# Second feed-forward output: rows 0 to 15 of g as seven block products, weights loaded in single halves, weight sums shared by VectorE and GpSimd

## The chip, the cores and the metric

The kernel runs on one core of one Trainium2 chip. The metric is device time in microseconds (us); lower is better. TensorE does matrix products into PSUM banks (`ps`), VectorE (DVE) and ScalarE (ACT) do elementwise work, GpSimd (POOL) does elementwise work between SBUF tiles, and SyncE (SP) issues most of the DMA transfers.

## What is computed

One layer for 128 prompt tokens and 512 sample tokens (640 together): feed-forward, token mixer, feed-forward, each with a residual, and a final norm. The change is in the second product of the second feed-forward:

```python
def _swiglu(h, w_in, w_out):
    a, b = jnp.split(h @ w_in, 2, axis=-1)
    return (jax.nn.silu(a) * b) @ w_out
...
    x = x + 0.5 * gt3 * _swiglu(h, w_ffn2_in, w_ffn2_out)
...
    y_prompt = _rmsnorm(xp, norm_final)
    y_sample = _rmsnorm(xs, norm_final)
```

`g = silu(a) * b` has 2816 rows (features) and 640 tokens; `w_ffn2_out` is 2816 x 1024 and is applied to all tokens.

## The kernel before

Every engine has its own hand-written list of instructions; semaphores order them. Precision is kept by splitting each operand into a part `_hi`, rounded to fp32r by ACT, and a rest `_lo = value - hi`, made by DVE; each product is then three matmuls: hi x hi, lo x hi, hi x lo.

The first product of the feed-forward ends in `strassen(1)`: 18 steps of seven products (`product`, L1043), each with 12 matmuls of 320 columns. In each step DVE makes four weight sums (`S_sum`, `S4f`), seven rests (`operand_lo`, L2269) and joins the PSUM results; each finished step makes one 128-row tile of g (`gate_pair`, L2282; `g_made(1, i)`). Steps 17 to 24 also transpose x (`turn_blocks`, L2273), which counts `xt_rdy`.

The second product, the stage that the change rewrites, is `out_rows` (matmuls at L1473) with tokens as rows of the output. There are 22 row tiles of g, 5 token tiles (tile 0 is the prompt) and 2 column halves of 512. A weight unit is a pair of row tiles in one half (128 x 1024, 512 KB): SP loads it into one of two `w_raw` slots (`load_out_rows`, L586), ACT splits it (`split_rows`, L1512), DVE makes the rest (L2109), PE uses it for 5 token tiles x 2 rows x 3 matmuls. The first half runs over all 11 units, then the second half. `halve_hi`/`halve_lo` (L1700, L2330) split g beforehand. After a half, DVE takes each token tile from PSUM, multiplies it by the gate and adds it to the residual `yo` (`residual_rows`, L2955 and L2958), which SP has loaded in 20 transposing transfers (L598); row sums of squares, roots and the final scaling follow, and the output goes out. GpSimd's list ends long before, with the mixer (L3121).

Of the kernel before, what the change touches and what calls it, by code (L numbers as in the profile page):

```python
# [76 lines left out]
UPC = KF // 2  # L77
OB = ((4, 5, 6, 7, 0), (1, 2, 3, 4, 5))
# [3068 lines left out]
```

## Time and profile before

| | us |
|---|---|
| runs (median of 3; lowest, highest) | 1291.76; 1290.07, 1291.81 |
| span of the profiled execution, first to last instruction | 1290.3 |
| TensorE busy in it | 1271.7 (99%) |
| VectorE / ScalarE / GpSimd busy in it | 929.5 / 553.6 / 99.9 |
| mean granted TensorE clock | 0.999 of full speed |

For the profiled execution the profile gives its span and no time of its own; the span lies between the lowest and the median of the timed runs, 1.5 below the median. The second output product starts at about 1134 us of the span and its last matmul at 1283.7, so the stage has about 150 us and what follows it 6.6.

### The profile page before, as it was taken

How to read it: one execution, taken by the hardware profiler on the slowest of the kernel's cores; microseconds unless marked ns; L12 is line 12 of the kernel's file. 1: busy time of each engine (PE TensorE's matmuls, PEld its weight loads, DVE VectorE, ACT ScalarE, POOL GpSimd, SP SyncE). 2: the span in 40 equal slices, each digit the busy share in tenths (PEclk: the TensorE clock that was granted, in tenths of full speed). 3: DMA queues.
4: the chain of work that ended last, by engine and by line, in shares of the span. 5: the costliest groups of instructions: out<-in, count | busy, mean ns of one | idle time of the engine just before them, and what ended most of it. 6: DMA issues, size and time to landing. Idle time of an engine off the chain costs nothing.

```text
span 1290.3 us, 23138 instructions
## 1 busy us (share of the span) xinstructions
PE 1271.7 (99%) x8909; PEld 1221.2 (95%) x8909; DVE 929.5 (72%) x1537; ACT 553.6 (43%) x920; POOL 99.9 (8%) x81
## 2 busy tenths in 40 slices
PE   9999999999999999999999999999999999999998
PEld 7889999999999999999999899999999999988886
DVE  5668877787887864666899867557988877771424
ACT  6514543445532224664433554336544343451223
POOL 0000000000000000002433663000000000000000
PEclk9999999999999999999999999999999999999999
DMA  9771423232476745348864552242243423274222
GB/s 372 296 271 31 117 78 98 69 94 63 142 219 189 217 119 142 89 116 192 246 201 100 146 157 83 66 71 78 66 129 97 142 72 98 65 185 103 71 83 98
DMA packets 238101, 170.02 MB, mean 132 GB/s; under 512 B 46305, under 2 KB 209606, under 8 KB 236998
## 3 DMA queue, kind: packets, MB, share of 16 engines
q1 hardware_dynamic: 234964, 165.51, 43.2%
q0 software_dynamic: 1440, 2.62, 1.5%
q8 instruction: 53, 0.87, 0.3%
q10 hardware_dynamic: 1618, 0.81, 0.2%
q14 instruction: 26, 0.21, 0.1%
HBM read 154.32 MB, written 19.83 MB: 135 GB/s over the span
## 4 chain that ended last, share of the span: by engine, by line
PE 80%; DVE 8%; DMA 5%; issue 3%; ACT 2%; POOL 2%; SPq 0%; POOLq 0%; DVEq 0%; ACTq 0%
PE ps L1043 32%; PE ps L850 26%; PE ps L1473 11%; PE ps L1420 3%; DMA d_ex<-d_gc 2%; PE ps L973 1%; DMA w_raw<-in_w_ffn_in 1%; PE ps L1406 1%; DVE cv L2513 1%; DVE w_lo L2109 1%; DVE sub_tmp L2633 1%; DMA cw_raw<-in_w_ada 1%; DVE pn L2178 1%; PE ps L918 1%; POOL Rc L3054 1%
## 5 line engine op out<-in xcount | busy, mean ns | idle before, releaser
L1512 ACT ACTIVATE w_hi<-w_raw 128x1024 fp32r<-128x1024 f32 (+1 forms) x101 | 105.1, 1041 | 308.2 <-PE ps L850 163.4
L2109 DVE TENSOR_TENSOR w_lo<-w_raw,w_hi 128x1024 fp32r<-128x1024 f32 (+1 forms) x101 | 125.5, 1243 | 126.5 <-ACT w_hi L1512 124.4
L850 PE MATMUL ps<-h_hi,w_hi 128*128 128x320 f32 x736 | 171.8, 315 | 0.7 <-DVE w_lo L2109 0.6
L850 PE MATMUL ps<-h_lo,w_hi 128*128 128x320 f32 x736 | 169.5, 311 | 0.0
L850 PE MATMUL ps<-h_hi,w_lo 128*128 128x320 f32 x736 | 169.2, 311 | 0.0
L850 PEld LDWEIGHTS ps<-h_hi,w_hi 128*128 128x128 f32 x736 | 123.6, 189 | 5.1 <-issue 4.9
L1043 PE MATMUL ps<-T_hi,S_hi 128*128 128x320 f32 x408 | 126.0, 309 | 0.0
L1043 PE MATMUL ps<-T_hi,S_lo 128*128 128x320 f32 x408 | 126.0, 309 | 0.0
L1043 PE MATMUL ps<-T_lo,S_hi 128*128 128x320 f32 x408 | 125.9, 309 | 0.0
L850 PEld LDWEIGHTS ps<-h_hi,w_lo 128*128 128x128 f32 x736 | 124.6, 189 | 0.0
L850 PEld LDWEIGHTS ps<-h_lo,w_hi 128*128 128x128 f32 x736 | 124.3, 189 | 0.0
L2434 DVE SCALAR_TENSOR_TENSOR cw_acc<-cw_raw,silu_c,cw_acc 128x1024 f32<-128x1024 f32 x70 | 86.1, 1280 | 7.6 <-DMA cw_raw<-in_w_ada 4.9
L1473 PE MATMUL ps<-w_hi,g_hi 128*128 128x512 f32 (+1 forms) x224 | 86.3, 385 | 0.0
L1473 PE MATMUL ps<-w_hi,g_lo 128*128 128x512 f32 (+1 forms) x224 | 86.3, 385 | 0.0
L1473 PE MATMUL ps<-w_lo,g_hi 128*128 128x512 f32 (+1 forms) x224 | 86.3, 385 | 0.0
L1043 PE MATMUL ps<-B_hi,A_hi 128*128 128x320 f32 x264 | 81.5, 309 | 0.5 <-issue 0.5
L1043 PE MATMUL ps<-B_lo,A_hi 128*128 128x320 f32 x264 | 81.4, 308 | 0.0
L1043 PE MATMUL ps<-B_hi,A_lo 128*128 128x320 f32 x264 | 81.4, 308 | 0.0
L850 PE MATMUL ps<-g_hi,w_hi 128*128 128x320 f32 x352 | 80.8, 311 | 0.6 <-DVE w_lo L2109 0.6
L850 PE MATMUL ps<-g_hi,w_lo 128*128 128x320 f32 x352 | 80.2, 309 | 0.0
L850 PE MATMUL ps<-g_lo,w_hi 128*128 128x320 f32 x352 | 80.2, 309 | 0.0
L1043 PEld LDWEIGHTS ps<-T_lo,S_hi 128*128 128x128 f32 x408 | 76.6, 188 | 0.0
(393 smaller groups left out, 2896.3 us busy)
## 6 DMA issues: line engine op xcount, KB each, us to landing
w_raw<-in_w_ffn_in SPq DMA_DIRECT2D x50, 512.0 KB, 4.8
cw_raw<-in_w_ada SPq DMA_DIRECT2D x40, 512.0 KB, 4.3
w_more<-in_w_ffn_in SPq DMA_DIRECT2D x34, 512.0 KB, 4.9
ada_w<-in_w_ada SPq DMA_DIRECT2D x16, 1024.0 KB, 8.8
w_raw<-in_w_ffn_out SPq DMA_DIRECT2D x30, 512.0 KB, 3.8
w_raw<-in_w_mix_in SPq DMA_DIRECT2D x28, 512.0 KB, 4.5
w_raw<-in_w_ffn_out SPq DMA_DIRECT2D x16, 448.0 KB, 3.9
w_raw<-in_w_mix_out SPq DMA_DIRECT2D x8, 512.0 KB, 3.8
```

Source lines behind the costliest of these rows:

```text
L850: last = pe.matmul(to[a_slot][b], w, m[:, k0 + k, part[b]], start=start and k == 0 and n == 0, stop=stop and k == kt - 1 and n == 2)
L918: last = pe.matmul(adap[32 * g:32 * g + 32, 0:512], ccol[:, k, :], ada_w[:, n % ADA, g * 512:(g + 1) * 512], start=k == 0, stop=k == KD - 1)
L973: pe.matmul(accw[s][b], w, m[:, k, PARTW[b]], start=k == 0 and n == 0, stop=k == KD - 1 and n == 2)
L1043: last = pe.matmul(to, a, m[:, k, :], start=not again and k == 0 and n == 0, stop=k == 3 and n == 2, skip_group_check=again)
L1406: last = pe.matmul(acc[s][b], w, m[:, k % 4, PART[b]], start=k == 0 and n == 0, stop=k == KD - 1 and n == 2)
L1420: last = pe.matmul(acc[s][b], w, m[:, k % 4, PART[b]], start=k == 0 and n == 0, stop=k == KD - 1 and n == 2)
L1473: last = pe.matmul(ps[bank][:, 0:f1 - f0], g, w, start=first and k == 0 and n == 0, stop=end and k == 1 and n == 2)
L1512: nc.scalar.activation(w_hi[:, slot, 0:kt * P], w_raw[:, slot, 0:kt * P], ACT.Copy).then_inc(hi_ready, 1)
L2109: nc.vector.tensor_tensor(w_lo[:, slot, 0:kt * P], w_raw[:, slot, 0:kt * P], w_hi[:, slot, 0:kt * P].bitcast(F32), ALU.subtract).then_inc( ...
L2178: last = nc.vector.tensor_tensor(dst[:, PARTW[b]], accw[a_slot][b], rinv[:, PARTW[b]], ALU.mult)
L2434: nc.vector.scalar_tensor_tensor(out=to[:, i, :], in0=raw_at(n)[:, :], scalar=silu_c[:, k, i:i + 1], in1=to[:, i, :], op0=ALU.mult, op1=AL ...
L2513: ins = nc.vector.scalar_tensor_tensor(out=cv[:, t0 + d:t1 - 1 + d], in0=cc[:, t0 + 1 - d:t1 - d], scalar=tap, in1=cv[:, t0 + d:t1 - 1 + d ...
```

## The change

For the 512 sample tokens and the 128-row tiles 0 to 15 of g ("rows" below), the output product is written as a 2 x 2 x 2 block product (token halves, row halves 0 to 7 and 8 to 15, column halves) with seven block products in place of eight. The prompt tile of these rows and rows 16 to 21 stay plain. With B11, B12 the two column halves of row k's weights and B21, B22 those of row 8 + k, DVE makes T3 = B12 + B22 (`w_third`), and GpSimd makes T2 = T3 + B11, T1 = B11 + B12 (`w_sums`) and later T4 = T2 + B21 in place of T2 (`w_last`). The sums of g (S1 to S4) are made on GpSimd during `strassen(1)` (`s_sums`, `s_last`; each call of `s_sums` is three instructions of 4 x 256 elements a partition). Signs in the code may differ from the textbook's.

PE runs in five parts: `four(k)`, k = 0 to 7 (4 weight pieces, each for two 128-token tiles); `left(k)`, k = 0 to 7 (3 pieces, 6 stripes); `plain` for half 0 (6 pieces, 5 stripes each); `right(k)` (2 pieces, 4 stripes); `plain` for half 1. A stripe is three matmuls of 512 columns. Weight pieces are now 128 x 512 (256 KB), 68 of them, in 8 buffers `w_raws`; 84 operands (raw pieces and sums) go through a ring of four `ring_hi` / `ring_lo` (`out_hi` on ACT, `out_lo` on DVE). `combine` (DVE, one operand in PSUM) joins block results into U1 and U3, and `fold` (GpSimd, 12 instructions) scales them by the gate and adds them to `yo`. The multiplication of the first half by the norm's gain (5 instructions) moves from DVE to GpSimd.

```diff
-UPC = KF // 2
-OB = ((4, 5, 6, 7, 0), (1, 2, 3, 4, 5))
+NH = 8
+NPL = KF - 2 * NH
+OB = ((0, 4, 5, 6, 7), (1, 2, 3, 0, 4))
+BX, BY, BZ, BW = (4, 5), (0, 1), (6, 7), (2, 3)
...
+                for n in range(R_ALL):
+                    if n == 4:
+                        sp.wait_ge(pr_done, LAST + 5)
+                    if n == 6:
+                        sp.wait_ge(*c12_rdy(SE[1] - 1))
+                    m = n - 8
+                    if 0 <= m < 3 * NH:
+                        k, j = divmod(m, 3)
+                        sp.wait_ge(*(t1_rdy, t3_rdy, t1_rdy)[j](k))
+                        if j == 2:
+                            sp.wait_ge(*lo_of(p_four(k, 0)))
+                    elif 3 * NH <= m < r_plain(0, 0):
+                        k, j = divmod(m - 3 * NH, 2)
+                        sp.wait_ge(*lo_of(p_left(k, j)))
+                        if j == 1:
+                            sp.wait_ge(*t4_rdy(k))
+                    elif m >= r_plain(0, 0):
+                        sp.wait_ge(*lo_of(m - r_plain(0, 0) + p_plain(0, 0)))
+                    row, c = w_block(n)
+                    sp.dma_start(w_raws[n % 8][:, :], w_out_v[1][:, row, OW * c:OW * c + OW]).then_inc(fr_in[n % 8], 16)
...
+                    if n >= 12 and n % 2 == 0 and (n - 12) // 2 < NC:
+                        t = (n - 12) // 2
+                        for b in range(4):
+                            sp.dma_start(yo[32 * b:32 * b + 32, t, :].rearrange("p (c j) -> p c j", j=32),
+                                         view(d_xb[0, 0, P * t + 32 * b:], [[T, 32], [32 * T, D // 32], [1, 32]])
+                                         ).then_inc(in_rows, 16)
...
+            def four(k):
+
+                lows = (g2_lo[:, k, P:3 * P], xs_lo[:, k, 2 * P:4 * P], g2_lo[:, k, 3 * P:5 * P], xs_lo[:, k, 0:2 * P])
+                for j, (i, banks) in enumerate(((0, BX), (3, BY), (1, BZ), (2, BW))):
+                    p = p_four(k, j)
+                    pe.wait_ge(*lo_of(p))
+                    if j < 2:
+                        pe.wait_ge(*rows_of(2 * k + j))
+                    for a in range(2):
+                        if k == 0 and j % 2 == 1:
+                            pe.wait_ge(*((c11_rdy, u2_rdy), (c21_rdy, c12_rdy))[j // 2][a](SE[1] - 1))
+                        last = stripe(p, banks[a], *block_rows(k, i, a, lows[j]), start=k == 0, stop=k == NH - 1)
+                    last.then_inc(fo_mm, 1)
...
+            def left(k):
+
+                p = p_left(k, 0)
+                pe.wait_ge(*lo_of(p))
+                pe.wait_ge(*rows_of(2 * NH + 2 * k + 1))
+                if k == 0:
+                    pe.wait_ge(fe_rdy, FE + 1)
...
+            def out_lo(p):
+
+                dve.wait_ge(fo_hi, FO_HI + p + 1)
+                if p < 4:
+                    dve.wait_ge(pr_done, LAST + (5, 5, 7, 7)[p])
+                nc.vector.tensor_tensor(ring_lo[p % 4][:, :], operand(p)[0][:, :], ring_hi[p % 4][:, :].bitcast(F32),
+                                        ALU.subtract).then_inc(fo_rdy, 1)
+
+            def w_third(k):
+
+                b12, b22 = (w_raws[(3 * k + j) % 8] for j in range(2))
+                dve.wait_ge(*raw_in(3 * k))
+                dve.wait_ge(*raw_in(3 * k + 1))
+                if k > 1:
+                    dve.wait_ge(*lo_of(p_four(k - 2, 2)))
+                else:
+                    dve.wait_ge(pr_done, LAST + 1)
+                nc.vector.tensor_tensor(T3b[k % 2][:, :], b12[:, :], b22[:, :], ALU.add).then_inc(ts_rdy, 1)
...
+            def rows_early_lo():
+
+                g_lo(0)
+                g_lo(1)
+                w_third(0)
+                out_lo(0)
+                g_lo(2)
+                w_third(1)
...
+            for k in range(NH - 1):
+                p = p_four(k + 1, 0)
+                out_lo(p)
+                out_lo(p + 1)
+                if k < NH - 2:
+                    g_lo(2 * k + 4)
+                out_lo(p + 2)
+                if k < NH - 2:
+                    w_third(k + 2)
+                    g_lo(2 * k + 5)
+                out_lo(p + 3)
+            for i in range(4):
+                g_lo(2 * NH + i)
+            out_lo(p_left(0, 0))
+            for a in range(2):
+                dve.wait_ge(fp_rdy, FP + a + 1)
+                combine(U1, a, U1[a][:, :], ps[BY[a]][:, :], ALU.add, 1, *mm_of(p_four(NH - 1, 1)))
+            out_lo(p_left(0, 1))
+            for a in range(2):
+                combine(U3, a, U1[a][:, :], ps[BZ[a]][:, :], ALU.add, 2, *mm_of(p_four(NH - 1, 2)))
+            out_lo(p_left(0, 2))
+            out_lo(p_left(1, 0))
+            for a in range(2):
+                combine(U3, a, ps[BW[a]][:, :], U3[a][:, :], ALU.subtract, 3, *mm_of(p_four(NH - 1, 3)))
+            for k in range(1, NH):
+                if k > 1:
+                    out_lo(p_left(k, 0))
+                if k < NH - 1:
+                    g_lo(2 * NH + 2 * k + 2)
+                out_lo(p_left(k, 1))
+                if k < NH - 1:
+                    g_lo(2 * NH + 2 * k + 3)
+                out_lo(p_left(k, 2))
...
+            def s_sums(b):
+
+                top, low = slice(4 * b, 4 * b + 4), slice(NH + 4 * b, NH + 4 * b + 4)
+                a11, a21, a22 = g32[:, top, P:3 * P], g32[:, top, 3 * P:5 * P], g32[:, low, 3 * P:5 * P]
+                s1, s2 = xs[:, top, 0:2 * P], xs[:, top, 2 * P:4 * P]
+                pool.wait_ge(*g_made(1, NH + 4 * b + 3))
+                nc.gpsimd.tensor_tensor(s1, a21, a22, ALU.subtract).then_inc(ps_rdy, 1)
+                pool.wait_ge(*s_made(4 * b))
+                nc.gpsimd.tensor_tensor(s2, s1, a11, ALU.subtract).then_inc(ps_rdy, 1)
+                nc.gpsimd.tensor_tensor(a21, a11, a21, ALU.subtract).then_inc(ps_rdy, 1)
...
+            pool.wait_ge(xt_rdy, KD)
+            s_sums(0)
+            s_last(0)
+            s_sums(1)
...
+                nc.gpsimd.tensor_tensor(T2s[k][:, :], T3b[k % 2][:, :], b11[:, :], ALU.add).then_inc(pt_rdy, 1)
+                if k > 1:
+                    pool.wait_ge(*lo_of(p_four(k - 2, 3)))
+                nc.gpsimd.tensor_tensor(T1b[k % 2][:, :], b11[:, :], b12[:, :], ALU.add).then_inc(pt_rdy, 1)
+
+            for k in range(NH):
+                w_sums(k)
+                if k == 1:
+                    pool.wait_ge(pr_done, LAST + 6)
+                    s_last(1)
...
+            def w_last(k):
+
+                pool.wait_ge(*raw_in(r_left(k, 1)))
+                pool.wait_ge(*lo_of(p_four(k, 1)))
+                nc.gpsimd.tensor_tensor(T2s[k][:, :], T2s[k][:, :], w_raws[r_left(k, 1) % 8][:, :], ALU.add
+                                        ).then_inc(pt_rdy, 1)
...
+            def fold(i):
+
+                step, a, added = i // 4, i // 2 % 2, i % 2
+                t = (3, 3, 1)[step] + a
...
+                if added:
+                    pool.wait_ge(pf_rdy, PF + i)
+                    nc.gpsimd.tensor_tensor(yo[:, t, cols], yo[:, t, cols], (U1 if step == 2 else U3)[a][:, :],
+                                            ALU.subtract if step == 2 else ALU.add).then_inc(pf_rdy, 1)
+                else:
+                    if step == 1:
+                        pool.wait_ge(pf_rdy, PF + 2 * a + 2)
+                    nc.gpsimd.tensor_tensor((U1 if step == 2 else U3)[a][:, :], (U1 if step else U3)[a][:, :],
+                                            gb[:, 1, cols], ALU.mult).then_inc(pf_rdy, 1)
+
+            for k in range(3):
+                w_last(k)
+            for k in range(3, NH):
+                fold(k - 3)
+                w_last(k)
+            for i in range(NH - 3, 12):
+                fold(i)
+            for t in range(NC):
+                if t == 0:
+                    pool.wait_ge(nf_in, 16)
+                pool.wait_ge(sq_rdy, NC + 2 * KD + t + 1)
+                nc.gpsimd.tensor_tensor(yo[:, t, 0:OW], yo[:, t, 0:OW], nf_b[:, 0:OW], ALU.mult).then_inc(yg_rdy, 1)
```

What the order of the instructions shows, in three places. First VectorE where `strassen(1)` ends and the stage begins. Before (`g_lo` are rests of g, `w_lo` of a weight unit, `pn` and `sa` the last joins of PSUM results):

```order
L2314 TENSOR_TENSOR pn<-rinv,ps 128x320 [waits gp_rdy,dve_ev,pr_done]
L2330 TENSOR_TENSOR g_lo<-g_195,g_hi 128x640 [waits gh_rdy] x2
L2109 TENSOR_TENSOR w_lo<-w_raw,w_hi 128x1024 [waits hi_ready,pr_done]
L2323 TENSOR_TENSOR pn<-rinv,ps 128x320 [waits pr_done]
L2330 TENSOR_TENSOR g_lo<-g_195,g_hi 128x640 [waits gh_rdy] x2
```

After, from the second rest on:

```order
L2630 TENSOR_TENSOR xs_lo<-xs,gs_hi 128x512 [waits e_rdy,gh_rdy]
L2649 TENSOR_TENSOR T3b_191<-w_row_197,w_row_198 128x512 [waits pr_done,in_ke1,in_ke0]
L2637 TENSOR_TENSOR ring_lo_209<-w_row_199,ring_hi_205 128x512 [waits pr_done,xm_rdy]
L2630 TENSOR_TENSOR g_lo<-g_235,gs_hi 128x512 [waits gh_rdy]
L2649 TENSOR_TENSOR T3b_192<-w_row_200,w_row_201 128x512 [waits pr_done,in_sel0,in_qk1]
L2594 TENSOR_TENSOR pn<-rinv,ps 128x320 [waits pr_done]
L2637 TENSOR_TENSOR ring_lo_210<-T2s_224,ring_hi_206 128x512 [waits pr_done,xm_rdy]
```

The second T3 sum, which waits for the weight pieces 3 and 4 (`w_row_200` and `w_row_201`), now stands ahead of the join into `pn` and of the rest of the first T2, both of which PE waits for. Second, VectorE inside the stage. Before, it held only this between two token tiles' ends:

```order
L2109 TENSOR_TENSOR w_lo<-w_raw,w_hi 128x1024 [waits hi_ready]
L2330 TENSOR_TENSOR g_lo<-g_195,g_hi 128x640 [waits gh_rdy] x7
L2109 TENSOR_TENSOR w_lo<-w_raw,w_hi 128x1024 [waits hi_ready] x9
L2955 TENSOR_TENSOR moved_189<-ps,gb 128x512 [waits oc_done,in_rows]
L2958 TENSOR_TENSOR yo<-yo,moved_189 128x512 [waits x_upd]
```

After, one round of `four` (the rests of row 1's four operands, two rests of g, and the T3 sum of row 2):

```order
L2637 TENSOR_TENSOR ring_lo_209<-w_row_202,ring_hi_205 128x512 [waits xm_rdy]
L2637 TENSOR_TENSOR ring_lo_210<-T2s_225,ring_hi_206 128x512 [waits xm_rdy]
L2630 TENSOR_TENSOR g_lo<-g_235,gs_hi 128x512 [waits gh_rdy]
L2637 TENSOR_TENSOR ring_lo_211<-T3b_192,ring_hi_207 128x512 [waits xm_rdy]
L2649 TENSOR_TENSOR T3b_191<-w_row_203,w_row_204 128x512 [waits t_rdy,st_lt,in_lt]
L2630 TENSOR_TENSOR xs_lo<-xs,gs_hi 128x512 [waits e_rdy,gh_rdy]
L2637 TENSOR_TENSOR ring_lo_212<-T1b_194,ring_hi_208 128x512 [waits xm_rdy]
```

Seven instructions, all with both inputs in SBUF, stand where PE uses 24 matmuls. Third, GpSimd, whose list before had nothing in this stage. After, from the last `w_sums` on:

```order
L3536 TENSOR_TENSOR T2s7_231<-T3b1_192,w_row7_204 128x512 [waits pr_done,op_rdy,wc_rdy,st_lt,in_sel1]
L3539 TENSOR_TENSOR T1b1_194<-w_row7_204,w_row5_202 128x512 [waits t_rdy]
L3551 TENSOR_TENSOR T2s0_224<-T2s0_224,w_row1_198 128x512 [waits t_rdy,in_ke1]
L3551 TENSOR_TENSOR T2s1_225<-T2s1_225,w_row3_200 128x512 [waits t_rdy,in_qk1]
L3551 TENSOR_TENSOR T2s2_226<-T2s2_226,w_row5_202 128x512 [waits t_rdy,in_sel1]
L3569 TENSOR_TENSOR U30_189<-U30_189,gb_196 128x512 [waits in_rows,rc_rdy]
L3551 TENSOR_TENSOR T2s3_227<-T2s3_227,w_row7_204 128x512 [waits t_rdy,st_lt]
L3564 TENSOR_TENSOR yo_195<-yo_195,U30_189 128x512 [waits eq_rdy]
L3551 TENSOR_TENSOR T2s4_228<-T2s4_228,w_row1_198 128x512 [waits t_rdy,in_ke1]
L3569 TENSOR_TENSOR U31_190<-U31_190,gb_196 128x512
```

The `w_last` additions (into `T2s`) and the folds (`U30`, `yo`) alternate from the sixth `combine` (`rc_rdy`) on; behind this piece two more folds alternate with `w_last`, and the last seven follow one another.

## Rows read from the trace of the kernel before

**Rows 1.** The page: busy us, share of the span, instructions of two engines.
```profile
PE 1271.7 (99%) x8909; PEld 1221.2 (95%) x8909; DVE 929.5 (72%) x1537; ACT 553.6 (43%) x920; POOL 99.9 (8%) x81
```

**Rows 2.** Chain that ended last, in time: start us, us, what.
```profile
1099.88 34.29 PE ps L1043 x234
1134.16 146.99 PE ps L1473 x648
...
1286.41 0.75 DVE yo L2984
```

**Rows 3.** Waits from 1150 to 1291: who waited for whom, us, times, longest.
```profile
ACT w_hi L1512 <- PE ps L1473: 100.3, 18, 5.7
DVE w_lo L2109 <- ACT w_hi L1512: 88.7, 17, 5.6
```

**Rows 4.** Timeline of DVE in strassen(1): start, us, instruction [idle before].
```profile
1018.57 0.69 DVE L2255 TENSOR_TENSOR S_sum<-w_more 128x512 f32<-128x512 f32 x1
1019.17 0.69 DVE L2256 TENSOR_TENSOR S_sum<-w_more 128x512 f32<-128x512 f32 x1
...
1021.58 0.84 DVE L2273 STREAM_TRANSPOSE xb<-x 128x640 f32<-128x640 f32 x1
1022.34 0.45 DVE L2323 TENSOR_TENSOR pn<-rinv,ps 128x320 f32<-128x320 f32 x1
1022.72 1.28 DVE L2269 TENSOR_TENSOR S_lo<-S_sum,S_hi 128x512 fp32r<-128x512 f32 x2
...
1026.95 0.49 DVE L2301 TENSOR_TENSOR rinv<-ssq,ps 128x320 f32<-128x320 f32 x1 [0.62 <-PE ps L1043]
...
1061.97 0.82 DVE L2282 TENSOR_TENSOR g<-sa,pn 128x640 f32 x1
```

**Rows 5.** Timeline of DVE, instructions with two SBUF inputs in the mixer.
```profile
614.50 4.00 DVE L2109 TENSOR_TENSOR w_lo<-w_raw,w_hi 128x1024 fp32r<-128x1024 f32 x1 [0.27 <-ACT w_hi L1512]
...
624.08 2.27 DVE L2109 TENSOR_TENSOR w_lo<-w_raw,w_hi 128x1024 fp32r<-128x1024 f32 x1
...
635.28 1.22 DVE L2109 TENSOR_TENSOR w_lo<-w_raw,w_hi 128x1024 fp32r<-128x1024 f32 x1
...
786.58 1.45 DVE L2780 TENSOR_TENSOR osq<-osq,qkv 128x512 f32<-128x512 f32 x1
```

**Rows 6.** Timeline of POOL at the same places.
```profile
615.54 1.87 POOL L3029 TENSOR_TENSOR kep<-qkv,Erow 128x512 f32<-128x512 f32 x1
623.99 1.27 POOL L3028 TENSOR_TENSOR qgp<-qkv,Erow 128x512 f32<-128x512 f32 x1 [6.58 <-DMA d_ke<-kep]
625.23 2.27 POOL L3029 TENSOR_TENSOR kep<-qkv,Erow 128x512 f32<-128x512 f32 x1
...
786.21 1.28 POOL L3121 TENSOR_TENSOR ot<-ot,zs 128x512 f32<-128x512 f32 x1 [0.32 <-ACT osq L1949]
```

**Rows 7.** POOL by line, the widest elementwise form: busy us, mean ns.
```profile
L3116 POOL TENSOR_TENSOR yc_lo<-yc,yc_hi 128x640 fp32r<-128x640 f32 x4 | 6.1, 1556 | 5.3 <-DVE Rc L2670 5.3
```

**Rows 8.** Timeline of ACT: first instruction behind the last step's fifth product.
```profile
1130.68 0.44 ACT L1689 ACTIVATE sa<-ps 128x320 f32<-128x320 f32 x1 [0.85 <-PE ps L1043]
```

**Rows 9.** DMA issues: count, KB each, median us from issue to landing.
```profile
QK<-d_qk SPq DMA_DIRECT2D x10, 256.0 KB, 2.7
```

**Rows 10.** Timeline of SP: the transfers of one token tile of yo.
```profile
1140.06 5.70 SPq L598 DMA_DIRECT2D yo<-d_xb  x4
```

**Rows 11.** Groups by line, 1150 to 1291 and (ACT) 1010 to 1110: busy, mean ns.
```profile
L2955 DVE TENSOR_TENSOR moved<-ps,gb 128x512 f32<-128x512 f32 x10 | 6.9, 687 | 1.3 <-PE ps L1473 1.3
L2973 DVE TENSOR_TENSOR yo<-yo,moved 128x256 f32<-128x256 f32 x2 | 0.8, 424 | 0.1
...
L1646 ACT ACTIVATE S_hi<-S_sum 128x512 fp32r<-128x512 f32 x24 | 13.4, 622 | 1.1 <-DVE S_sum L2258 1.0
```

More of the change, by code:

```diff
@@ L322, in hybrid_layer @@
+        nf_b = sb("nf_b", [P, D], F32, at=t2_at(7))
+        assert s4_at[1] + 4 * KB <= t2_at(7) and 4 * NPL * T <= 16 * KB
         HW4 = 4 * P
@@ L1493, in _ @@
-            last_two = (2 * UPC - 2, 2 * UPC - 1)
-            pe.wait_ge(lo_ready, U_F2O + 2 * UPC - 1)
-            for t in range(2):
-                out_rows(last_two[:1], 1, t)
-            pe.wait_ge(lo_ready, U_F2O + 2 * UPC)
+            for k in range(NH):
+                four(k)
+            for k in range(NH):
+                left(k)
+            for r in range(NPL):
+                pe.wait_ge(*lo_of(p_plain(0, r)))
+                pe.wait_ge(*rows_of(4 * NH + r))
+                for t in range(NC):
+                    last = plain(0, t, r, stop=r == NPL - 1)
+                    if r == NPL - 1 and t < NC - 1:
+                        last.then_inc(oc_done, 1)
+                last.then_inc(fo_mm, 1)
@@ new lines, in _ @@
+            for k in range(NH):
+                right(k)
+            for r in range(2):
+                pe.wait_ge(*lo_of(p_plain(1, r)))
+                for t in range(NC):
+                    if r == 0 and t >= 3:
+                        pe.wait_ge(*out_read(t - 3))
+                    last = plain(1, t, r, start=r == 0 and t >= 3, stop=r == 1 and t == NC - 1)
+                last.then_inc(fo_mm, 1)
+            for r in (2, 3):
+                pe.wait_ge(*lo_of(p_plain(1, r)))
+                for t in range(2):
+                    plain(1, t, r)
@@ new lines, in _ @@
+            for r in range(NPL):
+                g_lo(4 * NH + r)
+                out_lo(p_plain(0, r))
+            for b in range(2):
+                out_lo(p_right(0, b))
+                g_lo(4 * NH + NPL + b)
+            dve.wait_ge(in_rows, 16 * (T // 32 + 2))
+            for k in range(1, NH):
+                for j in range(2):
+                    out_lo(p_right(k, j))
+                if k > 1 and k - 2 < NC:
+                    residual_rows(0, k - 2)
+            for r in range(NPL):
+                out_lo(p_plain(1, r))
+                if r == 3:
+                    dve.wait_ge(sq_rdy, NC + 2 * KD + NC)
```

356 lines of the change are left out of this document (284 added, 72 removed).

## The prediction

> **What bounds the kernel now.** I read the page first: TensorE is busy for 99% of the span, VectorE for 72%, GpSimd for 8% [rows 1]. The chain that ended last, read in order of time, says where the end is set: from 1099.88 on it is matmuls of the 18 block steps (L1043), from 1134.16 the 648 full matmuls of the output stage (L1473) without a break, 146.99 us, so 0.227 us each, and then a tail to 1290.3 [rows 2]. The waits inside the stage say that nobody holds TensorE up: ScalarE waits 100.3 us for TensorE and VectorE 88.7 us for ScalarE [rows 3]. So the stage is bound by its matmuls and VectorE has most of its time free there. Taking matmuls out pays in full as long as VectorE, ScalarE, GpSimd and the loads keep that up; the rest of the work is to see whether they do.
>
> **What the change takes out.** Rows 0 to 15 of four sample tiles in two halves are 4 x 16 x 2 = 128 stripes; seven block products in place of eight make it 112. A stripe is three matmuls of 512 columns, 3 x 0.227 = 0.68 us [rows 2]. 16 stripes less are 48 matmuls, **-10.9 us**. By parts the new stage is: `four` 64 stripes (43.5 us, 5.44 a round), `left` 48 (32.7, 4.08 a round), the first plain part 30 (20.4), `right` 32 (21.8), the second plain part 30 (20.4): 138.8 us from 1134.0, if nothing holds it up.
>
> **What VectorE has to do for it.** An instruction on 512 columns lasts 0.69 us and the next starts 0.60 us after it [rows 4], so 0.60 is its price in a row. One round of `four` holds seven of them (four `out_lo`, two rests of g, one T3 sum): 4.2 us of 5.44. One round of `left` holds three `out_lo`, a rest of 512 and one of 256 columns (0.42 [rows 11]): 2.8 of 4.08. Alone, VectorE would keep up.
>
> **What GpSimd costs VectorE.** All of these VectorE instructions read both inputs from SBUF, and so do all new GpSimd instructions. The trace has such pairs. A rest of 1024 columns lasts 1.22 us at 635.28; the same one started at 624.08, 0.09 us behind a GpSimd multiplication (623.99, 1.27 us), lasts 2.27: it ends 1.09 us after the GpSimd instruction does [rows 5, 6]. The next GpSimd instruction (625.23) then lasts 2.27 too and ends 1.15 us after VectorE [rows 5, 6]. At 786.58 a 512-column one lasts 1.45 in place of 0.69, ending 0.54 after GpSimd's at 786.21 + 1.28 [rows 5, 6]. So the two take turns: neither streams while the other does, and each one that gets in between costs the other its own length. The Trainium skill, "SBUF — State Buffer", section "SBUF: two separate sides", says the same of a VectorE instruction with two SBUF inputs against a GpSimd one that reads SBUF: the one that starts first holds a shared port pair for the whole instruction, the other blocks fully. By that rule the sum is the one below.
>
> I therefore charge a busy VectorE with 1.2 us for each 512-column GpSimd instruction (1.15 and 1.24, the start to start of 623.99 and 625.23, are its ends [rows 6]); nothing would be the other bound, where it falls in VectorE's idle time or beside a join from PSUM. For 1024 columns no row stands; 1.27 for 512 and 1.56 for 640 [rows 6, 7] give 0.29 us for 128 more and so 2.4 us, which I take; the lower bound is 1.27 itself. The Trainium skill, "GPSIMD Engine Reference", section "Performance versus the Vector engine", has 4497 ns for 2048 columns; half of it is an estimate of 2.25, with which the sum would be about 1 us less.
>
> **Sums of g, inside the block steps.** `s_sums(0)` and `s_last(0)`, four instructions of 2.4 us, start when the last transpose ends, 1021.58 + 0.84 = 1022.4 [rows 4]. Step 25 starts about 3.6 us (two products and their join) ahead of the join at 1026.95, at 1023.35 [rows 4]. VectorE's two rests from 1022.72 on [rows 4] and the two after them are wanted by products that follow each other in 12.2 / 7 = 1.74 us. Behind one GpSimd instruction each, they come 2.4 + 0.6 = 3.0 us apart: the first is 0.3 late, the next three lose 1.26 each, and the third join, behind two more VectorE instructions, 0.5: 4.6 us. `s_sums(1)`, three instructions, starts behind the tile of g at 1061.97 + 0.82 [rows 4], right before VectorE waits for TensorE; only the last of its turns reaches a product, 0.8 us. Together **+5.4** (bounds 0 and the whole 7 x 2.4 = 16.8).
>
> **Start of the stage and `four`.** Weight piece 4 may be loaded when the last step's fifth product is done, 1130.7 [rows 8]; 256 KB of the same shape take 2.7 us to land [rows 9]: 1133.4. VectorE's second T3 sum waits for it, and behind it stand the join and all rests that TensorE wants from 1135.4 on. From 1133.4 to the rest of operand 31, the last of `four`, VectorE has 51 instructions of 0.60, a tile of g (0.82) and two joins from PSUM (0.45 each): 32.3 us. In the same time GpSimd has T2 and T1 of rows 1 to 7 and the first three T4, 17 x 1.2, and `s_last(1)`, 2.4: 22.8 us. 0.9 of it lies beside the joins. 32.3 + 22.8 - 0.9 = 54.2, so the rest is there at 1187.6 and its two stripes end at 1189.0; unhindered they would at 1134.0 + 43.5 = 1177.5: **+11.5**.
>
> **Into `left`.** ScalarE copies two PSUM banks behind the rest of operand 30 (1187.0), then rounds the first left piece, 3 x 0.62 [rows 11]; VectorE then needs one rest and one join (0.60 and 0.65, the latter from 0.69 [rows 11]): 1190.1, **+1.0**.
>
> **`left`.** GpSimd's folds may start behind the sixth join, 5.1 us into `left` (six joins and three rests). It then has 17 instructions in its list, five T4 sums and twelve folds, mostly without a wait for others, and VectorE and GpSimd alternate until it has done them: 17 x 1.2 = 20.4, and the VectorE instructions that get in between, 18 of 0.60 and 5 of 0.4. 5.1 + 20.4 + 12.8 = 38.3, which is the rest of the second piece of round 5. Its successor (0.6), that one's two stripes (1.4) and two rounds (8.2) end `left` at 48.5 in place of 32.7: **+15.8**. This is the largest term; its bounds are 0 and 20.4.
>
> **Behind it.** In the first plain part VectorE needs six times 0.60 + 0.75 for 20.4 us, and GpSimd is done. In `right`, two rests, a PSUM read and an addition (2.5 us) stand in a round of 2.72, and GpSimd's five gain products come in between while VectorE reads PSUM: **+0.5** (0 to 3). The tail stays as it is. ScalarE, at 0.62 or less for each of six in a round of `four`, is hidden behind 5.44.
>
> Sum: -10.9 + 5.4 + 11.5 + 1.0 + 15.8 + 0.5 = **+23.3**. Against the profiled execution's 1290.3 that is 1313.6; that span lies 1.5 below the median of the runs, and 1291.76 + 23.3 = 1315.1. I say 1315.
>
> **Rivals.**
> *The matmuls decide, and it is faster.* Place: rounds of `four` and `left`. VectorE's 4.2 us leave 1.24 of 5.44, so the change pays there if two GpSimd instructions cost it under 0.62 each. If they do, -10.9 and about 1.5 for the late piece 4 and some 0.5 elsewhere give 1283. For it: VectorE waits 88.7 us in the old stage [rows 3]. Against it: three pairs with the full price [rows 5, 6].
> *Half price.* If half of GpSimd's instructions fall into gaps, `four` loses 1.5, `left` 3 and the block steps 2: 1288; at three quarters about 1300.
> *GpSimd goes first more often.* The rest at 614.50 lasted 4.00 us and ended at 618.5, behind a GpSimd instruction that started 1.04 us after it (615.54, ended 617.4) [rows 5, 6]. If it is so in a third of the turns of `left` and `four`, some ten rests wait 1.2 longer: 1327.
> *The loads.* The 20 transfers of `yo` hold SP for up to 5.70 us a tile [rows 10] and now stand between the weight pieces of rows 4 to 7. From about 1140 on, five tiles at up to 5.70 and the 2.7 to land [rows 9] put piece 23, the last of `four`, at 1171.2, later by the pieces in between. An unhindered `four` starts its round 7 at 1172.1 and wants that piece 1.2 ahead, at 1170.9; I put the loss at 3 us (1286 with the first rival). With the turns above `four` comes to it some 10 us later and it costs nothing.
>
> **How the numbers follow.** Full price, 1303 to 1327: 0.57, the likeliest, so 1315. Three quarters or so, 1292 to 1303: 0.13. About half, 1286 to 1292: 0.08. Matmuls decide, under 1286: 0.13. GpSimd first, over 1327: 0.09. The range 1284 to 1328 leaves out about 2 in 10. 0.2% is 2.6 us and about what a measurement of this kernel can tell from no change: faster (under 1289.2) 0.17, same 0.06, slower (over 1294.4) 0.77.
>
> **What would show it.** Right: in the changed kernel VectorE's `ring_lo` of 512 columns average well over 0.69 us (about 1.2), GpSimd's additions over 1.27; TensorE waits for `ring_lo` in `four` and most in `left`, hardly in the plain parts; in step 25 it waits for `S_lo` for the first time. Wrong: TensorE runs through `four` and `left` with `ring_lo` at 0.69, or its waits there end with a transfer of `w_row`, or `left` takes about 33 us.

## The result, and the profile after

| | before | after |
|---|---|---|
| runs, median (lowest to highest), us | 1291.78 (1290.07 to 1296.36), 4 runs | 1316.68 (1315.78 to 1318.38), 4 runs |
| ratio | | 1.0188 (95% interval 1.0169 to 1.0207) |
| span of the profiled execution | 1290.3 | 1316.2 |

The kernel is 1.9% slower; 1315 was predicted. The page of after, the row that answers to [rows 1]:

```profile
PE 1274.6 (97%) x8861; PEld 1212.0 (92%) x8861; DVE 1023.8 (78%) x1626; ACT 588.0 (45%) x1002; POOL 190.4 (14%) x130
```

TensorE has 48 matmuls less and its share fell from 99% to 97%: it waits now. The waits from 1143 to 1238, that is from the stage's start to 8 us before the end of `left` (who waited for whom, us, times, longest), against [rows 3]:

```profile
PEld ps L1577 <- DVE ring_lo L2637: 27.7, 28, 2.8
...
PE ps L1577 <- DVE ring_lo L2637: 13.7, 15, 2.4
...
PE ps L1577 <- DVE U L3328: 1.5, 1, 1.5
```

Before, nobody held TensorE up in this stage. Now it and its weight loads wait for VectorE's rests `ring_lo`. The timeline of TensorE at the ends of the parts (the last row is the stage's last matmul):

```profile
1143.40 0.40 PE L1577 MATMUL ps<-ring_hi,gs_hi 128*128 128x512 f32 x1
...
1199.97 0.47 PE L1577 MATMUL ps<-ring_hi,gs_hi 128*128 128x512 f32 x1 [1.51 <-DVE U L3328]
...
1245.76 0.40 PE L1577 MATMUL ps<-ring_hi,gp_hi 128*128 128x512 f32 x1
...
1266.77 0.39 PE L1577 MATMUL ps<-ring_hi,gs_hi 128*128 128x512 f32 x1
...
1288.66 0.40 PE L1577 MATMUL ps<-ring_hi,gp_hi 128*128 128x512 f32 x1
...
1309.60 0.28 PE L1577 MATMUL ps<-ring_lo,gp_hi 128*128 128x256 f32 x1
```

So `four`, with the wait into `left`, lasts 56.6 us (43.5 unhindered), `left` 45.8 (32.7), the first plain part 21.0 (20.4), `right` 21.9 (21.8), the second 21.2 (20.4). The same rows, taken for every kernel below, give the times of its parts; where the code of a part is the same, `four` and the plain parts repeat to some hundredths of a us from one kernel's profile to another's, far better than the total does. `left`, in which TensorE's clock falls, repeats less well: 45.8 to 46.1, and once 47.8. A round is the 24 matmuls of one row in `four` (18 in `left`), numbered by k from 0.

The pairs of VectorE and GpSimd, against [rows 4 to 6]. First the sums of g in step 25, GpSimd and then VectorE:

```profile
1026.77 2.39 POOL L3511 TENSOR_TENSOR xs<-g 128x1024 f32<-128x1024 f32 x1 [235.00 <-DVE xb L2544]
1029.23 2.71 POOL L3513 TENSOR_TENSOR xs<-xs,g 128x1024 f32<-128x1024 f32 x1
1031.91 2.85 POOL L3514 TENSOR_TENSOR g<-g 128x1024 f32<-128x1024 f32 x1
1034.72 2.84 POOL L3520 TENSOR_TENSOR s<-g,xs 128x1024 f32<-128x1024 f32 x1
```

```profile
1026.98 5.51 DVE L2540 TENSOR_TENSOR S_lo<-S_sum,S_hi 128x512 fp32r<-128x512 f32 x2
1032.42 0.47 DVE L2561 TENSOR_TENSOR sa<-rinv,ps 128x320 f32<-128x320 f32 x1
1032.82 2.49 DVE L2540 TENSOR_TENSOR S_lo<-S_sum,S_hi 128x512 fp32r<-128x512 f32 x1
1035.23 2.88 DVE L2540 TENSOR_TENSOR A_lo<-w_more,A_hi 128x512 fp32r<-128x512 f32 x1
```

Two rests that took 1.28 us together take 5.51. The join that reads PSUM keeps its 0.47 in the middle of a GpSimd instruction. The 2.39 is the first price for 1024 columns; 2.4 was extrapolated, and the estimate of 2.25 from the Trainium skill, "GPSIMD Engine Reference", section "Performance versus the Vector engine", lies 0.14 under it. Then `left`, where T4 sums and folds meet the rests, VectorE and GpSimd:

```profile
1204.55 0.68 DVE L2630 TENSOR_TENSOR g_lo<-g,gs_hi 128x512 fp32r<-128x512 f32 x1
1205.15 0.68 DVE L2637 TENSOR_TENSOR ring_lo<-w_row,ring_hi 128x512 fp32r<-128x512 f32 x1
...
1208.49 0.41 DVE L2630 TENSOR_TENSOR g_lo<-g,gs_hi 128x256 fp32r<-128x256 f32 x1
1208.97 1.63 DVE L2637 TENSOR_TENSOR ring_lo<-T2s,ring_hi 128x512 fp32r<-128x512 f32 x1
1210.53 1.78 DVE L2637 TENSOR_TENSOR ring_lo<-w_row,ring_hi 128x512 fp32r<-128x512 f32 x1
1212.23 1.78 DVE L2630 TENSOR_TENSOR g_lo<-g,gs_hi 128x512 fp32r<-128x512 f32 x1
...
1235.10 1.78 DVE L2637 TENSOR_TENSOR ring_lo<-w_row,ring_hi 128x512 fp32r<-128x512 f32 x1
1236.80 0.68 DVE L2630 TENSOR_TENSOR g_lo<-g,gs_hi 128x512 fp32r<-128x512 f32 x1
```

```profile
1204.70 5.36 POOL L3569 TENSOR_TENSOR U<-U,gb 128x512 f32<-128x512 f32 x1 [8.50 <-DVE U L3328]
1210.02 1.75 POOL L3551 TENSOR_TENSOR T2s<-T2s,w_row 128x512 f32<-128x512 f32 x1
1211.72 1.73 POOL L3564 TENSOR_TENSOR yo<-yo,U 128x512 f32<-128x512 f32 x1
...
1234.71 1.62 POOL L3564 TENSOR_TENSOR yo<-yo,U 128x512 f32<-128x512 f32 x1
```

From 1208.9 to 1236.3 the two alternate, one VectorE and one GpSimd instruction every 1.70 us where VectorE's has 512 columns (0.60 alone: 1.10 for a turn). TensorE starves in this stretch, and its clock falls (windows: busy us and count of PE, PEld, DVE, ACT, POOL, granted clock, DMA share, GB/s):

```profile
1218.90:1223.90 5.00, 2.60 (x9) 1.51 (x9) 5.00 (x4) 1.98 (x4) 5.00 (x4) 1.00 0.19 52
1223.90:1227.30 3.40, 3.35 (x8) 2.69 (x9) 3.40 (x3) 0.00 (x0) 3.40 (x3) 0.50 0.26 77
```

After five microseconds in which it was busy for 2.6, it ran 3.4 us at the lower level, 1.2 GHz: eight matmuls at 0.43 in place of 0.23, 1.6 us.

One part of the difference is not the change's. The eighth store of x to `d_xb`, ahead of everything that the change touches, is issued at 1026.72 here and at 1022.45 before: this execution lost 4.3 us in the mixer, whose code is the same (spans of the other three: 1313.5 to 1314.6). In the kernels below, whose code is the same up to that store, it is issued between 1019.0 and 1025.7. The stage itself is 21.6 longer: 5.1 up to its start (116.69 us from that store to the first matmul, 111.55 before), 13.1 in `four` and into `left`, 13.1 in `left`, 1.2 behind it, less 10.9.

### The profile page after: what moved, and what is told of

It is laid out like the page before. It is cut to its first block and busy times, and to the rows that moved or that the text cites. A ratio compares the mean times of both kernels' runs of the same rounds, so it can differ in the third digit from the quotient of the medians.

```text
span 1316.2 us, 23475 instructions
## 1 busy us (share of the span) xinstructions
PE 1274.6 (97%) x8861; PEld 1212.0 (92%) x8861; DVE 1023.8 (78%) x1626; ACT 588.0 (45%) x1002; POOL 190.4 (14%) x130
## 5 line engine op out<-in xcount | busy, mean ns | idle before, releaser
L1693 ACT ACTIVATE w_hi<-w_raw 128x1024 fp32r<-128x1024 f32 (+1 forms) x79 | 81.8, 1035 | 210.3 <-PE ps L964 167.3
L2380 DVE TENSOR_TENSOR w_lo<-w_raw,w_hi 128x1024 fp32r<-128x1024 f32 (+1 forms) x79 | 102.7, 1301 | 38.3 <-ACT w_hi L1693 36.2
L3417 POOL DMA_DIRECT2D d_ex<-d_gc x10 | 8.4, 987 | 605.3 <-DMA d_gc<-grow 575.7
L1157 PEld LDWEIGHTS ps<-T_hi,S_hi 128*128 128x128 f32 x408 | 76.6, 188 | 2.6 <-DVE S_lo L2540 2.6
L1157 PEld LDWEIGHTS ps<-T_hi,S_lo 128*128 128x128 f32 x408 | 76.6, 188 | 0.0
```

The source lines that it names most:

```text
L1157: last = pe.matmul(to, a, m[:, k, :], start=not again and k == 0 and n == 0, stop=k == 3 and n == 2, skip_group_check=again)
L1693: nc.scalar.activation(w_hi[:, slot, 0:kt * P], w_raw[:, slot, 0:kt * P], ACT.Copy).then_inc(hi_ready, 1)
L2380: nc.vector.tensor_tensor(w_lo[:, slot, 0:kt * P], w_raw[:, slot, 0:kt * P], w_hi[:, slot, 0:kt * P].bitcast(F32), ALU.subtract).then_inc( ...
L3417: pool.dma_start(d_ex[2 * m + d], gc_rows(m, d), accum_op=ALU.add).then_inc(in_sum, 16)
```

## The experiments

All parts, in us. "To stage" is from the eighth store of x to the stage's first matmul; "four" includes the wait into `left`; the first plain part, `right` and the second plain part together are 64.1 in all kernels.

| kernel | to stage | four | left | median, us |
|---|---|---|---|---|
| after | 116.7 | 56.6 | 45.8 | 1316.7 |
| folds late | 116.7 | 57.7 | 34.1 | 1306.5 |
| sums of g spread | 112.2 | 56.6 | 47.8 | 1310.3 |
| yo contiguous | 116.7 | 56.6 | 45.8 | 1315.4 |
| T2, T1 on VectorE | 116.7 | 54.8 | 45.8 | 1313.8 |
| T2, T1 as copies | 116.7 | 52.3 | 45.8 | 1312.9 (one run) |
| T2 made twice | 116.7 | 63.2 | 45.8 | 1317.0 (one run) |
| T2, T1 as constants | 116.7 | 50.1 | 46.0 | 1308.7 (one run) |
| as T2, T1 on VectorE, folds and yo late | 116.7 | 50.1 | 34.8 | 1295.9 |
| all together | 112.2 | 45.8 | 35.1 | 1288.2 |

The theory is that of the prediction: GpSimd's instructions with SBUF inputs and VectorE's take turns. Its rivals are the loads (the transfers of `yo` hold the weight pieces up) and VectorE's own work.

**Folds late.** GpSimd's list:

```diff
-            for k in range(3):
-                w_last(k)
-            for k in range(3, NH):
-                fold(k - 3)
-                w_last(k)
-            for i in range(NH - 3, 12):
+            for k in range(NH):
+                w_last(k)
+            pool.wait_ge(*mm_of(p_left(NH - 1, 2)))
+            for i in range(12):
                 fold(i)
```

> GpSimd's twelve folds wait for the last matmul of the part left, the five T4 sums among them run ahead; nothing is left out. In the changed kernel left lasts 45.8 us (first matmul to the first of the plain part). Turns: twelve instructions less that take turns with VectorE, 1.2 each, bring left to 33 to 36 us; the plain part behind it, where VectorE has 8.1 us to do in 20.4, takes them for 0 to 2 us more. Total about 10 to 12 below the changed kernel, 1305. Rival, the weight pieces or the ring of four operands hold left up: left stays above 43 and the total within 2 of 1316.7.

1306.5 us (ratio to before 1.009, 1.006 to 1.012). `left` lost 11.7 us and its rounds from round 2 on take 4.08, the bare matmuls; no half-speed stretch is left in the stage. The plain part behind it, now with the folds, still takes 21.0: VectorE's rests take turns there too, but TensorE does not wait for them. The turns with the folds, and the half-speed stretch that came with them, were nearly all of `left`'s loss. "Four" is 1.1 longer: the fourth T4 sum, which no fold holds back now, starts at 1195.43 and takes a turn ahead of the joins that `left` waits for. So 10.5 of the 11.7 are left.

**Sums of g spread.** Each call now waits for a tile of g of its own:

```diff
+            AT = ((12, 13, 14), (16, 17))
...
                 pool.wait_ge(*s_made(4 * b))
+                pool.wait_ge(*g_made(1, AT[b][0]))
                 nc.gpsimd.tensor_tensor(s2, s1, a11, ALU.subtract).then_inc(ps_rdy, 1)
+                pool.wait_ge(*g_made(1, AT[b][1]))
                 nc.gpsimd.tensor_tensor(a21, a11, a21, ALU.subtract).then_inc(ps_rdy, 1)
...
+            pool.wait_ge(*g_made(1, AT[0][2]))
             s_last(0)
```

> The sums of g wait for later tiles of g, so that each but two starts behind a tile of g, where VectorE waits for TensorE, one a step; nothing is left out. Turns: TensorE's waits for S_lo and A_lo in steps 25 and 29 (5.0 us by the start of the stage in the changed kernel) fall to 0 to 1.5; total 3.5 to 5 below the changed kernel, about 1312. Rival, the delay does not come from the turns but from what the sums read and write: it only moves to later steps, total within 1.5 of 1316.7.

The way to the stage is 4.5 us shorter (0.6 over before in place of 5.1). TensorE's waits up to the stage's first microseconds:

```profile
PE ps L1577 <- DVE ring_lo L2637: 2.8, 2, 1.7
PE ps L1157 <- DVE S_lo L2540: 0.3, 1, 0.3
```

The same seven instructions cost almost nothing in VectorE's idle time. The total is 1310.3 (ratio 1.0117, 1.0087 to 1.0147); in the profiled execution `left` had two half-speed stretches in place of one and lasted 2.0 longer, which takes 2.0 off the gain there.

**yo contiguous.** The chain that ended last in after goes through SP and the loads in `four` (start, us, what):

```profile
1167.68 2.28 SPq L709
1170.62 4.33 DMA w_row<-in_w_ffn_out
1175.07 1.16 POOL T2s L3536
1176.23 3.23 DMA w_row<-in_w_ffn_out
```

So the loads had to be tried. The transfers of `yo` read whole rows; the transposition of the residual is left out:

```diff
-                            sp.dma_start(yo[32 * b:32 * b + 32, t, :].rearrange("p (c j) -> p c j", j=32),
-                                         view(d_xb[0, 0, P * t + 32 * b:], [[T, 32], [32 * T, D // 32], [1, 32]])
+                            sp.dma_start(yo[32 * b:32 * b + 32, t, :], view(d_xb[0, 0, :], [[D, 32], [1, D]])
```

> The 20 transfers of yo read contiguous rows in place of the transposing pattern, so the residual that is added is not the right one; SP should be held for about 0.5 us by each in place of about 1.0. Turns: a round of four stays at about 6.4 us, since seven VectorE instructions of 0.6 and two turns of 1.2 are 6.6; total within 1.5 of 1316.7. The loads: rounds 3 to 7 of four fall towards 5.44, four by 4 to 5 us, total about 1312.

SP was held 1.7 to 2.7 us a tile in place of 3.3 to 8.4, and no part changed by 0.1 us. The chain took one of two nearly equal paths; shortening it showed that VectorE's was the one that counts.

**T2, T1 on VectorE.** `w_sums` becomes `w_two` in VectorE's list, behind the last rest of a round:

```diff
                 out_lo(p + 3)
+                if k < NH - 2:
+                    w_two(k + 2)
```

> T2 and T1 of all rows on VectorE in place of GpSimd, so VectorE has 16 instructions more in four; folds and T4 stay; nothing is left out. Turns: VectorE's price for one is 0.6 where GpSimd's cost it 1.2, so a round needs 9 x 0.6 = 5.4 in place of 6.6 and four takes 45 to 48 us in place of 56.6 to the first matmul of left; total 8 to 10 below the changed kernel, 1307 or 1308. Rival, VectorE simply has too much to do at the pace that it shows (0.95 a ring_lo): 9 x 0.95 = 8.5 a round, four and the total about 15 longer. Rival, the loads of yo: rounds 3 to 7 stay at 6.4 and the total falls by 3 at most.

1313.8 us (ratio 1.0161, 1.0130 to 1.0192); the expected 1307 was missed, and by its total alone this kernel can't be told from after (1.0169 to 1.0207). The parts can: VectorE with two more instructions a round is faster where no GpSimd stands beside it: rounds 1 to 3 take 5.5 us (nine instructions at 0.60), where rounds 2 and 3 of after take 7.4 and 6.4. But rounds 4 to 6 take 7.1, 7.3 and 6.3. Waits from 1160 to 1180:

```profile
ACT ring_hi L1918 <- DMA w_row<-in_w_ffn_out: 7.4, 2, 4.2
PEld ps L1577 <- DVE ring_lo L2637: 3.9, 3, 1.9
PE ps L1577 <- DVE ring_lo L2637: 2.5, 2, 1.5
```

Round 0 takes 9.3 (9.7 in after); here it holds one wait of 1.95 us and a half-speed stretch (granted clock 0.50 from 1142.7 to 1145.9) that after does not have there. In rounds 4 to 6, with the turns gone, the weight pieces behind the transfers of `yo` come too late. The rival that cost nothing in after was the next limit.

**Folds and yo late besides.** As the run before, with the folds of the first, and `gb` and `yo` one by one:

```diff
-                    if n == 10:
+                    if n == 22:
...
-                    if n >= 12 and n % 2 == 0 and (n - 12) // 2 < NC:
-                        t = (n - 12) // 2
-                        for b in range(4):
+                    if 23 <= n < 23 + 4 * NC:
+                        t, b = divmod(n - 23, 4)
```

> As the run with T2 and T1 on VectorE, and besides the folds behind left, and the transfers of gb and yo one by one behind the weight pieces 22 to 42 in place of four at a time behind pieces 10 to 20; nothing is left out. In the run before, rounds 4 to 6 of four lasted 7.1, 7.3 and 6.3 us where rounds 1 to 3 took 5.5. The loads: all these rounds take 5.5, four falls from 54.8 to 50 or 51, left is 34 to 36 as with late folds; total 15 below that run, near 1297. Rival, VectorE cannot keep up for longer than three rounds: rounds 4 to 6 stay above 6.3 and only the folds' 11.5 are gained.

Rounds 1 to 6 of `four` all take 5.5 us, 4.2 less than rounds 1 to 6 of the run before; `four` falls by 4.7 to 50.1. The median is 1295.9 us, ratio 1.0019 (1.0000 to 1.0038). Two half-speed stretches are left, in round 0 of `four` and at the start of `left`.

**T2 made twice.** The price of a turn by itself:

```diff
+                if k > 1:
...
+                    nc.gpsimd.tensor_tensor(scr[:, :], T3b[k % 2][:, :], b11[:, :], ALU.add).then_inc(scr_rdy, 1)
                 nc.gpsimd.tensor_tensor(T2s[k][:, :], T3b[k % 2][:, :], b11[:, :], ALU.add).then_inc(pt_rdy, 1)
```

> For rows 2 to 7 GpSimd makes T3 + B11 once more, into a scratch tile, before T2: six more additions in four, nothing left out. Turns: each costs VectorE 1.1 us, rounds of 6.4 become 7.5, four goes from 56.6 to 61 to 64. Rival, GpSimd's instructions fit between VectorE's and four is held up by something else: four stays within 1.5 of 56.6.

Six additions more make `four` 6.6 us longer. TensorE's timeline, its one long wait a round, first in after:

```profile
1177.21 0.50 PE L1577 MATMUL ps<-ring_hi,gs_hi 128*128 128x512 f32 x1 [0.31 <-DVE ring_lo L2637]
...
1183.62 0.50 PE L1577 MATMUL ps<-ring_hi,gs_hi 128*128 128x512 f32 x1 [0.31 <-DVE ring_lo L2637]
```

and with the additional sums:

```profile
1172.93 0.50 PE L1578 MATMUL ps<-ring_hi,gs_hi 128*128 128x512 f32 x1 [1.08 <-DVE ring_lo L2638]
...
1180.42 0.50 PE L1578 MATMUL ps<-ring_hi,gs_hi 128*128 128x512 f32 x1 [1.07 <-DVE ring_lo L2638]
```

6.41 becomes 7.49: 1.08 us for one turn, in a round where VectorE has no time to give.

**Copies and constants.** What must GpSimd do to shut VectorE out? T2 and T1 with one input, and with none; the sums themselves are left out, the order and the widths stay:

```diff
-                nc.gpsimd.tensor_tensor(T2s[k][:, :], T3b[k % 2][:, :], b11[:, :], ALU.add).then_inc(pt_rdy, 1)
+                nc.gpsimd.tensor_copy(T2s[k][:, :], T3b[k % 2][:, :]).then_inc(pt_rdy, 1)
```

```diff
+                nc.gpsimd.memset(T2s[k][:, :], 1.0).then_inc(pt_rdy, 1)
```

> GpSimd's sixteen additions T2 and T1 become copies with one input from SBUF (T2 is then T3 and T1 is B11, so the output is not the product); order, waits and widths stay. Theory, what takes turns is two inputs on both engines: beside a copy VectorE's ring_lo lasts 0.69, a round of four falls from 6.4 to 5.4 to 5.6, four from 56.6 to 50 or less (the first rounds keep the sum s_last(1) and the late weight piece 4). Rival, any GpSimd instruction that reads SBUF shuts VectorE out: rounds stay between 6 and 6.4 and four above 54.

> T2 and T1 become constants written by GpSimd, with no input from SBUF (the output is not the product); order, waits and widths stay. If it is GpSimd's reading that shuts VectorE out, the rests of T1 and of the piece behind it last 0.69 on VectorE as the others do, where they last 1.30 and 0.91 beside copies and 1.77 and 1.36 beside additions; rounds 1 to 3 take 5.5. Rival, writing does it too: these rests still last 0.9 or more.

Timeline with copies, GpSimd and VectorE:

```profile
1157.67 0.92 POOL L3536 COPY T2s<-T3b 128x512 f32<-128x512 f32 x1 [2.80 <-DVE T3b L2649]
1158.54 1.07 POOL L3539 COPY T1b<-w_row 128x512 f32<-128x512 f32 x1
```

```profile
1158.04 1.09 DVE L2637 TENSOR_TENSOR ring_lo<-T1b,ring_hi 128x512 fp32r<-128x512 f32 x1
1159.06 1.09 DVE L2637 TENSOR_TENSOR ring_lo<-w_row,ring_hi 128x512 fp32r<-128x512 f32 x1
```

A rest beside a copy lasts 1.09, not 0.69, and the next starts 1.02 later: the theory that two inputs on both engines are needed fell. A copy takes its turn too; it is only short (0.42 for a turn), and 7 x 0.60 + 2 x 0.42 = 5.0 fits into a round, so rounds 1 to 3 came out at 5.5 to 5.6 as expected, for another reason. Rounds 4 to 6 took 6.6 to 6.9, and ScalarE waited there for weight pieces (9.0 us in three waits from 1165 to 1194), so that "four" fell to 52.3 and not to the expected 50; with constants these rounds take 5.9 to 6.8. With constants, GpSimd and VectorE:

```profile
1159.16 0.53 POOL L3536 MEMSET T2s<- 128x512 f32 x1 [4.50 <-DVE T3b L2649]
1159.63 0.53 POOL L3539 MEMSET T1b<- 128x512 f32 x1
```

```profile
1158.93 0.69 DVE L2630 TENSOR_TENSOR xs_lo<-xs,gs_hi 128x512 fp32r<-128x512 f32 x1
1159.53 0.68 DVE L2637 TENSOR_TENSOR ring_lo<-T1b,ring_hi 128x512 fp32r<-128x512 f32 x1
```

They lie side by side and neither is longer. So it is GpSimd's reading of SBUF, not its writing, that takes turns with a VectorE instruction of two SBUF inputs. The Trainium skill, "SBUF — State Buffer", section "SBUF: two separate sides", names just this case, a VectorE operation with two SBUF inputs against a GpSimd one that reads SBUF; the three forms agree.

**gp_hi 1 KB further.** For the 0.233 us of the plain parts' matmuls, `at=at_x` of `gp_hi` became `at=at_x + 1024`.

> The rounded prompt-and-plain rows gp_hi lie 1 KB further on in SBUF; nothing is left out. In the changed kernel a matmul of the two plain parts takes 0.2333 us where one of right takes 0.227, which makes 21.0 and 21.2 of 20.4 us. If the address within a few KB decides, the plain part goes to 20.4; rival, it is the region of SBUF or the operand's pattern: it stays at 21.0. The total is not expected to tell.

The plain part stays at 21.0 (1315.3 us, one run). A shift by 1 KB changes nothing; more was not tried.

**All together.** As the kernel with folds and `yo` late; besides, T4 and the second `s_last` go to VectorE too, the sums of g are spread, T3 of row 1 stands behind the rests of row 0, and the last tile of g (`gate_pair`) behind two rests of row 1. The main lines:

```diff
+            w_last(0)
             out_lo(p_left(0, 1))
...
                 out_lo(p_left(k, 1))
+                if k < NH - 1:
+                    w_last(k + 1)
...
+                if k == 1:
+                    s_last_dve()
```

> All at once: T2, T1, T4 and the last sum of g on VectorE, the sums of g behind one tile of g each, folds behind left, gb and yo late, T3 of row 1 behind the rests of row 0; nothing is left out. With GpSimd out of the stage up to plain, terms by the runs so far against the kernel before: -10.9 for the matmuls, 0.5 for the sums of g, 1 to 2 for the first round, 0.7 for matmuls of 0.230 to 0.233 in place of 0.227 in four, 1.7 into left, 1.4 in left, 1.4 in the plain parts: about -4 to -3, 1288 (1286 to 1291). Rival, VectorE at 5.4 of 5.44 us a round has no slack and each late operand adds up: four 3 to 6 longer, 1291 to 1295, no gain over the kernel before.

1288.2 us against 1293.7 for the kernel before, run beside it: ratio 0.9968 (0.9951 to 0.9985). Its page, and TensorE's wait from 1134 to 1220:

```profile
PE 1263.8 (98%) x8861; PEld 1210.5 (94%) x8861; DVE 1004.5 (78%) x1651; ACT 588.0 (46%) x1002; POOL 143.3 (11%) x105
```

```profile
PEld ps L1576 <- DVE ring_lo L2636: 5.5, 9, 1.2
PE ps L1576 <- DVE ring_lo L2636: 1.4, 2, 0.8
```

VectorE runs 25 instructions more than in after, is busy for 19 us less, and TensorE waits less; of the 10.9 us that the seven products save, 4 are left (0.0032 x 1293.7). The largest step against the kernel with folds and `yo` late is round 0 of `four`: 9.3 there, 5.5 here. There `s_last(1)` on GpSimd (2.75 us) made a T1 sum on VectorE last 2.90 ahead of the second T3 sum and of the join into `pn`; here neither `s_last(1)` nor that T3 sum stands ahead of them. What each of these moves gives was not measured by itself.

## Why the prediction was right, point by point

The signs that it named are there. Over `four` and `left` `ring_lo` averages 1.20 us, and GpSimd's T2, T1 and T4 sums 1.7; TensorE waits for `ring_lo` 5.4 us in `four`, 8.5 in `left` and not at all in the plain parts. Ahead of the stage, where it had no wait before, it waits for rests of the block steps:

```profile
PE ps L1157 <- DVE S_lo L2540: 1.9, 3, 0.8
...
PE ps L1157 <- DVE A_lo L2540: 1.5, 2, 0.8
```

- **The matmuls, -10.9.** 624 matmuls stand where 672 did, and most have a pitch of 0.227. Right; the tail stayed as it was.
- **Sums of g, +5.4.** 5.1. VectorE's first join of a step is 4.2 late by the step before the second set and 5.1 at the end, so 4.2 and 0.9 to 1.0 where 4.6 and 0.8 were worked out; spreading the sums gave 4.5 of it back.
- **Start and `four`, +11.5.** The last matmul of `four` starts 54.67 us after its first; with 0.23 for itself that is 54.9: +11.4. Inside, a round in the middle takes 6.41, not the 6.6 of 7 x 0.60 + 2 x 1.2, since a turn costs 1.1 (7 x 0.60 + 2 x 1.1 = 6.4); rounds 0 to 2 lose 6.3 together; in them lie the join and the rests that stand behind the late piece 4, and `s_last(1)`. So the middle was put too dear and the start too cheap, and that the two errors cancel is luck.
- **Into `left`, +1.0.** 1.7; 1.5 of it a wait for the join into `U`.
- **`left`, +15.8.** 13.1: the mechanism holds, the size was off. The alternation was to begin behind the sixth join; it began 4.2 us later: while VectorE's instructions followed each other closely, the first fold got no turn (5.36 us long), and VectorE got ahead. And a turn cost 1.1. Against that stands 1.6 for the half-speed stretch, which the prediction did not have. Without it `left` would have lost 11.5, an estimate: 13.1 less 1.6.
- **Behind it, +0.5.** 1.2, but not from the gains: `right`, where they stand, lost 0.1. The plain parts lost 0.6 and 0.7 to matmuls of 0.233 us, without a wait; added up one by one the parts behind `left` give 1.4, and 0.2 of it is rounding.
- **Not in the sum:** 4.3 in the mixer of the profiled execution. It stands against terms that were 1.7 too high, so the span lies 2.6 over the 1313.6. The median lies 1.6 over the 1315.1; what the mixer cost in the other three executions no profile shows. So the mechanism was right and each large term within a fifth; that the total came out within 2 us is in part luck.

The rivals: **matmuls decide** wanted two turns under 1.24 a round and fell with 2 x 1.1; constants in place of sums show what it would have looked like. **Half price** fell with 1.08 for each further sum in a full round. **GpSimd first** fell: in `left` it was VectorE that kept GpSimd out. **The loads** cost nothing, as argued; without turns their price is 4.2, not 3.

The Trainium skill, "SBUF — State Buffer", section "SBUF: two separate sides", says that whoever starts first holds the ports for the whole instruction. Where the two alternate the trace agrees; by the start times of the profile it does not everywhere. The fold at 1204.70 (5.36 us) waited until eight VectorE instructions were done, seven of which started after it, and only then did the two alternate. And the rest of 4.00 us at 614.50, on which the prediction built its third rival, had two GpSimd instructions to wait for: the one at 615.54, which started after it [rows 5, 6], and one that was under way when it started:

```profile
614.28 1.88 POOL L3028 TENSOR_TENSOR qgp<-qkv,Erow 128x512 f32<-128x512 f32 x1
```

What decides who comes next is open; no run tried it.

## What to carry to other kernels

Before elementwise work goes to an idle GpSimd, ask whether VectorE is busy at the same time with instructions of two SBUF inputs: if so, each sum costs VectorE more (1.1 us) than doing it itself (0.60), and it belongs in VectorE's idle time or under matmuls that do not wait. A shorter list of matmuls is worth only what the engines that feed it can keep up with, so count their price in a round against TensorE's before counting matmuls. When a limit is taken away, look for the next one at once: here the loads, which had cost nothing.

## What was not expected of the hardware

- GpSimd's reading from SBUF, even with one input (a copy), takes turns with VectorE; its writing (a constant, 0.53 us) does not.
- GpSimd may wait through eight VectorE instructions in a row (1204.70, 5.36 us); here it got in when VectorE paused (0.07 us at 1208.9), and afterwards they alternate.
- TensorE's clock fell to 1.2 GHz for 3.4 us in `left`, right behind waits; it did so too in the mixer of this execution (626.5 to 630). With folds late and with all together it did not fall between the first and the last matmul of the stage, but with folds and `yo` late it fell twice there, though TensorE waits less in that kernel than with folds late alone (4.3 us against 8.8). So fewer waits do not always keep it up.
- The pitch of matmuls in the plain parts, which use `gp_hi`, is 0.233 us, and 0.231 in the stripes of `four` that use `xs_lo`; `gp_hi` and `xs_lo` lie in the same region of SBUF. In the other stripes of `four` it is 0.227. Why is open.
